# A hybrid decoder step: final norm weights loaded in the tail, unbounded slot scatter, merged and split semaphores

**Trace summary.** The page is one execution under the profiler, slowest core; times in us unless marked ns, Lnnn a source line. Parts: engine busy times, 40 slices in busy tenths (PEclk is TensorE's granted clock), DMA queues, the critical chain, the costliest instruction groups (busy, mean ns, idle before and its releaser), DMA issues.

```text
span 1598.7 us, 20949 instructions
## 1 busy us (share of the span) xinstructions
PE 1375.1 (86%) x6824; PEld 786.0 (49%) x6824; DVE 827.9 (52%) x1742; ACT 332.8 (21%) x901; POOL 245.4 (15%) x356
## 2 busy tenths in 40 slices
PE   5899999999999899999999698777887788877881
PEld 4548557575585665855847564532332232322330
DVE  1296685875857848668587323462223222222225
ACT  3123223232222322212323211101111111111112
POOL 2211121111210211012111100014111111111110
PEclk9999999999999999999999779778999899998996
DMA  8921030311202202103020440259999999999994
GB/s 193 162 54 41 28 94 2 80 40 28 69 25 61 61 25 56 40 28 94 0 54 19 169 131 40 101 232 405 414 416 402 418 403 397 413 398 414 386 372 185
DMA packets 126884, 277.85 MB, mean 174 GB/s; under 512 B 21500, under 2 KB 95158, under 8 KB 102134
## 3 DMA queue, kind: packets, MB, share of 16 engines
q1 hardware_dynamic: 103990, 196.21, 34.0%
q10 hardware_dynamic: 10704, 66.06, 11.3%
q0 software_dynamic: 12160, 15.19, 3.0%
HBM read 272.43 MB, written 30.62 MB: 190 GB/s over the span
## 4 chain that ended last, share of the span: by engine, by line
PE 48%; DMA 21%; DVE 19%; issue 7%; ACT 5%; ACTq 0%; DVEq 0%; SPq 0%; POOLq 0%; POOL 0%
DMA arena<-in_w_up 18%; PE PB L1505 10%; PE PB L1161 7%; DVE arena L1679 5%; PE PB L1155 5%; DVE arena L1651 4%; PE PB L1111 4%; PE PB L1429 4%; PE PB L1239 2%; PE PB L1267 2%; DMA arena<-in_w_gate 1%; PE PB L1132 1%; PE PB L1088 1%; PE PB L1361 1%; PE PB L1322 1%
## 5 line engine op out<-in xcount | busy, mean ns | idle before, releaser
L1505 PE MATMUL PB<-arena 128*64 128x512 f32 x1024 | 263.5, 663 | 79.9 <-DMA arena<-in_w_up 67.7
L1505 PEld LDWEIGHTS PB<-arena 128*64 128x64 f32 x1024 | 76.5, 151 | 239.4 <-issue 145.9
L2023 DVE TENSOR_SCALAR arena<-arena 128x256 f32<-128x256 f32 x32 | 9.4, 294 | 327.5 <-ACT arena L996 327.4
L1155 PE MATMUL PB<-arena 128*128 128x384 f32 x512 | 171.2, 488 | 6.5 <-DVE arena L1652 6.5
L1161 PE MATMUL PB<-arena 128*128 128x128 f32 x1280 | 167.6, 286 | 6.2 <-ACT arena L874 5.5
L1137 PE MATMUL PB<-arena 128*128 128x512 f32 x384 | 169.1, 596 | 0.0
L1161 PEld LDWEIGHTS PB<-arena 128*128 128x128 f32 x1280 | 157.0, 199 | 14.2 <-ACT arena L874 7.4
L935 ACT ACTIVATE arena<-PB 128x512 f32<-128x512 f32 (+3 forms) x116 | 60.0, 521 | 384.7 <-PE PB L1513 211.5
L1155 PEld LDWEIGHTS PB<-arena 128*128 128x128 f32 x512 | 95.4, 190 | 70.8 <-DVE arena L1652 7.6
L1525 PE MATMUL PB<-arena 128*64 128x512 f32 x512 | 118.4, 605 | 12.1 <-DMA arena<-in_w_down 11.6
L1137 PEld LDWEIGHTS PB<-arena 128*128 128x128 f32 x384 | 71.6, 190 | 88.0 <-issue 87.5
(11 more groups left out here) (436 smaller groups left out, 1991.5 us busy)
## 6 DMA issues: line engine op xcount, KB each, us to landing
arena<-in_w_gate SPq DMA_DIRECT2D x64, 1024.0 KB, 11.0
arena<-in_w_down SPq DMA_DIRECT2D x64, 1024.0 KB, 19.5
arena<-in_w_up ACTq DMA_DIRECT2D x60, 1024.0 KB, 13.9
arena<-in_w_in SPq DMA_DIRECT2D x58, 512.0 KB, 6.2
Sb<-in_state_dn SPq DMA_DIRECT2D x8, 512.0 KB, 4.1
out<-Sb POOLq DMA_DIRECT2D x8, 512.0 KB, 3.9
arena<-in_w_out SPq DMA_DIRECT2D x1, 4096.0 KB, 12.2
arena<-in_w_up SPq DMA_DIRECT2D x4, 1024.0 KB, 7.5
```

Source lines behind the costliest of these rows:

```text
L1155: last = mm(gate_bank[(n + 1) % 2][0:R, 0:3 * P], hT[:, c, n * P:n * P + R], wrow[:, c, :, :].rearrange("p g k -> p (g k)"), start=c == 0, ...
L1505: last = mm(gu_bank[a][half[k], :], xT[:, a, c, half[k]], wgu[a][:, k, :, c, :], start=c == 0, stop=c == KC - 1)
```

**Starting point.**

- time, median of 3 runs: 1602.71 us (1600.42 to 1605.14)
- time of the profiled execution: 1600.42 us
- its span: 1598.7 us
- mean granted TensorE clock: 0.933
- busy: TensorE, VectorE, ScalarE, GpSimd: 1375.1, 827.9, 332.8, 245.4 us
- DMA: 277.85 MB, mean 174 GB/s

**Task.**

```python
def hier_moe(h, ...):
    ...
    top_v, top_i = lax.top_k(elog, TOP_K)                # 2 experts of the chosen group
    wts = jax.nn.softmax(top_v, axis=-1) * gval
    ...
    def expert_block(args):
        xi, e = args
        return (jax.nn.silu(xi @ w_gate[e]) * (xi @ w_up[e])) @ w_down[e]
    ...
x = x + mixed @ w_out
x = x + hier_moe(rmsnorm(x, norm_ffn_w), ...)
y = rmsnorm(x, norm_final_w)
```

**Change tried.**

- The final norm weights (norm_final_w, broadcast to 128 partitions, 512 KB written) were loaded into the tile Sb at the start of the expert stage. They are now loaded into a tile of their own in the arena, in the tail, in SyncE's queue between the first and the second y2 load.
- VectorE waits for them ahead of the first weigh and not ahead of the first norm_out.
- The y2 loads of blocks 2, 3 and 4 count on one semaphore, and VectorE's wait ahead of weigh 2 (and of 3 and 4) is for all three (48).
- The ten slot scatters have no bounds check.
- The seven small loads at the start count on two semaphores (four and three) where they counted on one, and each waiter waits for its own.
- The semaphore s_passed, which is only counted up, is split by engine.

```diff
-        nfin = Sb[:, :, :].rearrange("p a b -> p (a b)")
+        nfin = cut(D)
...
-        ye_out, yg_in = (s_ye_out0, s_ye_out1), (s_yg_in0, s_yg_in1, s_yg_in2, s_yg_in3, s_yg_in4)
+        ye_out, yg_in = (s_ye_out0, s_ye_out1), (s_yg_in0, s_yg_in1, s_yg_in2)
...
-            sp.dma_start(relm, rel_map).then_inc(s_small_in, 16)
-            sp.dma_start(rtab[0:32, :], rel_bias).then_inc(s_small_in, 16)
-            sp.dma_start(rtab[33:34, :], sinks.unsqueeze(0)).then_inc(s_small_in, 16)
+            sp.dma_start(relm, rel_map).then_inc(s_rel_in, 16)
+            sp.dma_start(rtab[0:32, :], rel_bias).then_inc(s_rel_in, 16)
+            sp.dma_start(rtab[33:34, :], sinks.unsqueeze(0)).then_inc(s_rel_in, 16)
...
             for k in range(2):
                 load_down(0, k, k)
-            sp.dma_start(nfin, norm_final_w.partition_broadcast(P)).then_inc(s_fin_in, 16)
...
             for n in range(NT):
                 R = rows_of[n]
-                sp.dma_start(yg[0:R, n, :, :], y2_rows[n * P:n * P + R, :, :]).then_inc(yg_in[n], 16)
+                sp.dma_start(yg[0:R, n, :, :], y2_rows[n * P:n * P + R, :, :]).then_inc(yg_in[min(n, 2)], 16)
+                if n == 0:
+                    sp.dma_start(nfin, norm_final_w.partition_broadcast(P)).then_inc(s_fin_in, 16)
...
                     pool.indirect_dma_start(slot_d[:, :], bass.IndirectOffsetOnAxis(ap=dsti[0:R, n, k:k + 1], axis=0),
-                                            tokid[0:R, n, k:k + 1], None,
-                                            bounds_check=OV * CAP - 1, oob_is_err=False).then_inc(s_scat_out, 16)
+                                            tokid[0:R, n, k:k + 1], None).then_inc(s_scat_out, 16)
...
-            pe.wait_ge(s_small_in, 112)
+            pe.wait_ge(s_rel_in, 48)
             pe.wait_ge(s_rtab_set, 1)
...
-            dve.wait_ge(s_small_in, 112)
+            dve.wait_ge(s_rel_in, 48)
             dve.wait_ge(s_pool_set, 3)
...
+            dve.wait_ge(s_fin_in, 16)
             def weigh(n):
 
                 R = rows_of[n]
-                dve.wait_ge(yg_in[n], 16)
+                dve.wait_ge(yg_in[min(n, 2)], 16 if n < 2 else 48)
...
             def norm_out(n):
                 R = rows_of[n]
                 dve.wait_ge(s_r_exp, NT + n + 1)
-                if n == 0:
-                    dve.wait_ge(s_fin_in, 16)
```

More of the change, by code:

```diff
@@ L281, in program @@
         s_small_in = sem("small_in")
+        s_rel_in = sem("rel_in")
         s_rel_out = sem("rel_out")
@@ L338, in program @@
         s_yg_in2 = sem("yg_in2")
-        s_yg_in3 = sem("yg_in3")
-        s_yg_in4 = sem("yg_in4")
         s_slots_moved = sem("slots_moved")
@@ L373, in program @@
         s_rtab_set = sem("rtab_set")
-        s_passed = sem("passed")
+        s_pe_passed = sem("pe_passed")
+        s_pool_passed = sem("pool_passed")
         s_gm_ready = sem("gm_ready")
@@ L666, in _ @@
                 pool.dma_start(s_v[b, W - L:W, :], kvrow[b * L:(b + 1) * L, NP, 2 * HD:]).then_inc(s_kv_out, 16)
-            pool.wait_ge(s_small_in, 112)
+            pool.wait_ge(s_small_in, 64)
             with pool.Fori(0, H) as h:
@@ L686, in _ @@
                         pool.wait_ge(s_crow_ready, h + 1)
-                        pool.sem_inc(s_passed, 1)
+                        pool.sem_inc(s_pool_passed, 1)
                         pool.dma_start(p_conv[:, :, ds(h * P, P)], crow[0:3, :, :]).then_inc(s_conv_out, 16)
@@ L789, in _ @@
             g8 = lambda k: tmp[:, 40 * k:40 * k + 40].rearrange("p (n h) -> p n h", n=NT)
-            act.wait_ge(s_small_in, 112)
+            act.wait_ge(s_small_in, 64)
             act.wait_ge(s_ba_ready, 1)
@@ L1118, in head @@
                 pe.wait_ge(s_sS_done, 1 + h)
-                pe.sem_inc(s_passed, 1)
+                pe.sem_inc(s_pe_passed, 1)
                 for g in range(3):
@@ L1591, in _ @@
             g8 = lambda k: tmp[:, 40 * k:40 * k + 40].rearrange("p (n h) -> p n h", n=NT)
-            dve.wait_ge(s_small_in, 112)
+            dve.wait_ge(s_small_in, 64)
             dve.wait_ge(s_dve_own, ch.value())
```

**Outcome.** The edit cost 1.2% of the run time.

| | before | after |
|---|---|---|
| time, median | 1601.57 us (4 runs, 1598.48 to 1605.14) | 1617.91 us (4 runs, 1614.80 to 1624.12) |
| ratio to before | | 1.0117, 95% interval 1.0090 to 1.0144 |
| time of the profiled execution | 1600.42 us | 1622.32 us |
| its span | 1598.7 us | 1620.7 us |

The change made the kernel 1.2% slower, about 18.7 us by the ratio; the ratio rests on all 29 executions of the kernel after, the median on four of them, so the medians are only 16.3 us apart. The two profiled executions are 22.0 us apart, and the spans divide at three marks: the first slot scatter (before 1078.78, after 1079.53), the first y2 load (1571.55 and 1588.77) and the end. From start to scatter the kernel after takes 0.75 us more, from scatter to y2 load 16.5 us more, and from there to the end 4.8 us more.

A forecast was written before the change was run, and what follows sets the result against it. It took weights to set the pace during the scatters, and the y2 loads, then VectorE, to pace the tail. +4.4 + 2.5 - 1.0 = +5.9 us on 1602.7 gave 1608.6 us, range 1603.5 to 1613.5.

The forecast's parts named there:

- the price of the small writes: Slot scatters: 1088 entries now really written as 4-byte packets cost at most 4.3 us, taken as 2.5, all on the path.
- The tail: From the y2 loads on: third block waits for the last three loads behind 512 KB of norm weights, starting 4.4 us later.
- the earlier wait for the norm weights: In the tail, ahead of the first block: it starts 1.3 us later, hidden in the third block's 4.4 us delay.
- The head: Start of the expert stage: without the 512 KB norm-weight load, the first gathers land up to 1.3 us sooner, taken as 1.0.
- The split semaphores of the start and the renamed one: Start of the kernel and semaphore s_passed: load waits end before the activations the waiters follow, and renaming moves nothing; no effect.

**Why the prediction was wrong.**

The kernel became 1.2% slower, 1617.9 us instead of 1601.6 (+18.7 us by the ratio). The forecast was +5.9 us and 1608.6 us: 4.4 us more in the tail, 2.5 for the scatter's writes, 1.0 less at the start of the expert stage. The direction was foreseen, but the time lies above the range forecast (1603.5 to 1613.5).

**Main cause.** The slot scatter without its bounds check really writes the entries that were dropped before, as 4-byte words: all 1088, two for each of 544 tokens (the gate weights were loaded 64 times, once for each expert, so no expert overflowed), with those of neighbouring tokens in neighbouring words of DRAM. While such writes are under way, the stream of weight loads slows down to less than half: 190 GB/s from 1085 to 1110 us where it was 412, with the DMA engines shown as busy throughout, in a stage that waits for weights (TensorE has nothing to do from 1095 to 1100). Dropping the check alone, in the kernel before, cost 1.07% (+17 us, interval 0.66 to 1.48%, which is 10.6 to 23.8 us). With the check kept but its limit raised so that nothing is dropped, it cost 1.07% as well. With the same unchecked writes put 512 bytes apart it cost nothing (0.9988, 0.9964 to 1.0012).

**The step that failed: the price of the small writes.** It was put at 2.5 us and bounded by 4.3 us, from the mean time of that queue's packets (63 ns) times 1088 over 16 engines. Measured alone it was about 17 us, 14.5 more than taken, where the whole forecast is 12.8 us short. The step took it that a packet costs the engine time which its own queue's row shows. But that row didn't move: 12160 packets and 3.0% of the engines' time before and after. What moved was the packets of the weights: from 292 to 573 ns each in SyncE's queue in that stretch, and from 279 to 341 ns in ScalarE's. A mean over packets of other kinds (1.2 KB each on average over the span) says nothing about writes that get in each other's way, so 4.3 us was no upper bound. That the number of packets did not change shows too that the count was no measure of how many entries were written.

The Trainium skill, in "DMA: Bandwidth & Descriptors" under Specifications, says that below 512 bytes the DMA does a read-modify-write. No trace here shows whether it does so. What the traces show is that the size alone isn't the cause: 4-byte writes 64 or 512 bytes apart are as small and land in 5.8 and 5.9 us, as fast as the dropped ones (6.1), and only adjacent words, at 13.8 us, are slow.

**The tail: right.** It was said that VectorE would start on the third block of y2 (weigh 2) 4.4 us later, since it now waits for all of the last three y2 loads, behind 512 KB of norm weights. It started 16.4 us after the first y2 load was issued instead of 11.6, 4.8 us later, and everything behind it moved along. The kernel after with only the bounds check put back was 4.3 us slower than before (1.0027, 1.0003 to 1.0051). The two parts: with the norm weights alone in the tail, the time from the first y2 load to the end grew by 1.9 us (27.1 to 29.0), 0.6 us more than the 1.3 that their bytes would take at 402 GB/s, and the common wait added 2.9 us. Each of these is read from one profile. The two single measurements, +17 and +4.3 us, add up to 21.5 us, within the interval of the whole (0.90 to 1.44%, 14.4 to 23.1 us). The remark that the earlier wait for the norm weights is hidden holds for the kernel after, where weigh 2 waits anyway; without the common wait it is that delay which reaches the end, as VectorE goes from the first block to the third without waiting for a load.

**The head: a gain that doesn't reach the end.** Taking the 512 KB of norm weights from the start of the expert stage was to bring 1.0 us. From the first gather to the first slot scatter the profile after shows 32.5 us instead of 34.1, but the kernel with unchecked scatters alone, whose norm weights stay where they were, shows 32.5 too. Among the kernels with a check there is a difference: 33.0 us in both whose norm weights are moved, 34.1 in both whose are not. It is not seen further on: from the first gather to the first y2 load it is 541.7 us in the kernel after and 541.6 with unchecked scatters alone, and 526.1 and 528.3 in the two checked kernels with moved norm weights against 526.8 before. With one profile each, a gain of 1 us is neither shown nor excluded.

**The rest.** The split semaphores of the start and the renamed one brought nothing that shows, as forecast: with the check back, the kernel after loses 4.3 us in all (0.5 to 8.2), and the tail alone accounts for 4.5. The traces can't say more, as the profiles differ by up to 12 us in the stretch before the first slot scatter; an effect of a few us there would not be seen.

What it is that collides in neighbouring 4-byte writes, whether engines wait for each other at one line of the memory or the writes queue up behind one another, is not settled: the runs show that 4 bytes between neighbours cost and 64 don't, and nothing between 4 and 64 was tried. Spacing them out also stretched the region written, from two runs of about 2 KB to two of 35 KB or more, so a rival stands untested: that the smallness of the region counts, and not that the words touch.

**What to carry to other kernels.**

A bounds check on a scatter can do work: if it drops most entries, taking it away adds real writes, and writes of single words next to each other can halve the bandwidth of the other queues while they run (412 to 190 GB/s here). Price a new kind of transfer by its own measurement or place unwanted entries at least 64 bytes apart, and look for its cost in GB/s and in the time of the other queues' packets, since busy share and its own row may stay as they are. In a chain of load and compute, one semaphore for several loads makes the first user wait for the last of them: 2.9 us here for three loads.

**What the runs showed of the hardware that was not expected.**

- 1088 words of 4 bytes, scattered by ten DMAs to neighbouring addresses beside a stream of 400 GB/s, cost the kernel 17 us; 64 bytes apart, the rate is 407 GB/s while they run.
- A DMA share of 1.0 doesn't mean full bandwidth: at 1.25 and 1.08 shown, 136 and 192 GB/s were moved.
- The queue of the scatters shows 12160 packets whether the entries are dropped or written.
